# First tile's branches in another order, its scan cut into quarters, and the weight casts dealt anew

**Trace summary.** How to read it: one execution, slowest core, us unless ns; L and a number is a source line. 1 busy time by engine, 2 the same in 40 slices (tenths; PEclk the granted TensorE clock), 3 DMA queues, 4 the chain that set the end, 5 groups by cost and what they waited for, 6 DMA issues and landing times.

```text
span 1505.3 us, 29299 instructions; the slowest of 8 cores (1486.7 to 1505.3 us)
## 1 busy us (share of the span) xinstructions
PE 1227.7 (82%) x10368; PEld 951.6 (63%) x10368; DVE 751.1 (50%) x1530; ACT 626.1 (42%) x1327; POOL 371.9 (25%) x472
## 2 busy tenths in 40 slices
PE   2989966719786899899959997998688989959993
PEld 0566634517674777668837775786466767837782
DVE  6766785382227452643455538335444372245513
ACT  3644423403353454334534543245366433344531
POOL 0769530541314000034320000344000013430003
PEclk9999977859897999989969998999799999969997
DMA  8796947458993999353313333433132343313331
GB/s 178 125 133 91 138 81 169 113 70 125 185 183 113 165 197 178 136 197 140 113 47 128 117 112 132 184 110 130 46 124 96 100 153 147 99 56 114 131 135 61
DMA packets 39774, 190.12 MB, mean 126 GB/s; under 512 B 9040, under 2 KB 9936, under 8 KB 25936
## 3 DMA queue, kind: packets, MB, share of 16 engines
q1 hardware_dynamic: 25984, 143.68, 28.7%
q0 software_dynamic: 13648, 44.57, 21.8%
HBM read 223.56 MB, written 39.65 MB: 175 GB/s over the span
## 4 chain that ended last, share of the span: by engine, by line
PE 55%; DVE 15%; issue 11%; ACT 6%; POOL 6%; DMA 5%; DVEq 0%; ACTq 0%; POOLq 0%; SPq 0%
PE ps L546 43%; ACT s_arena L1334 2%; DVE s_arena L1922 2%; DVE s_arena L1914 2%; PE ps L591 2%; PE ps L866 2%; DVE s_arena L1812 2%; POOL s_arena L2111 2%; DMA s_arena<-wsrc 2%; PE ps L613 2%; DMA s_wB<-wbf 2%; PE ps L864 1%; DMA s_wA<-wbf 1%; POOL s_arena L2018 1%; POOL s_arena L2019 1%
## 5 line engine op out<-in xcount | busy, mean ns | idle before, releaser
L546 PE MATMUL ps<-s_arena,s_wA 128*128 128x260 bf16 (+1 forms) x6784 | 846.8, 283 | 130.5 <-DVE s_arena L1914 43.8
L546 PEld LDWEIGHTS ps<-s_arena,s_wA 128*128 128x128 bf16 x6784 | 666.9, 100 | 285.6 <-issue 166.1
L2111 POOL TENSOR_TENSOR s_arena<-s_arena 128x520 f32<-128x520 f32 (+1 forms) x64 | 103.1, 1642 | 649.9 <-DVE s_arena L1846 649.9
L1854 DVE SCALAR_TENSOR_TENSOR s_arena<-s_arena,ps 128x520 f32<-128x520 f32 (+1 forms) x96 | 66.9, 697 | 213.7 <-ACT s_arena L1215 112.0
L1922 DVE SCALAR_TENSOR_TENSOR s_arena<-s_arena,s_prm 128x520 f32<-128x520 f32 (+1 forms) x88 | 67.2, 764 | 180.9 <-ACT s_ahist L1339 180.9
L1215 ACT ACTIVATE s_arena<-ps,s_hbias 128x520 f32<-128x520 f32 (+1 forms) x96 | 66.6, 696 | 191.5 <-PE ps L546 191.5
L1846 DVE SCALAR_TENSOR_TENSOR s_arena<-s_arena,s_prm,s_rstd 128x520 f32<-128x520 f32 (+1 forms) x64 | 81.5, 1320 | 99.2 <-ACT s_rstd L1084 98.7
L1322 ACT COPY s_arena<-s_ahist 128x2 f32<-128x2 f32 x132 | 21.1, 191 | 210.9 <-PE ps L546 209.2
L1061 ACT ACTIVATE s_sq<-s_arena 128x520 bf16<-128x520 f32 (+1 forms) x120 | 74.4, 634 | 20.6 <-POOL s_arena L2111 9.9
L1334 ACT ACTIVATE s_arena<-ps,s_prm 128x520 f32<-128x520 f32 (+1 forms) x132 | 81.2, 658 | 0.0
L1366 ACT COPY s_arena<-ps 128x520 f32<-128x520 f32 (+1 forms) x32 | 19.0, 594 | 133.0 <-PE ps L546 133.0
(11 more groups left out here) (240 smaller groups left out, 1561.3 us busy)
## 6 DMA issues: line engine op xcount, KB each, us to landing
s_wA<-wbf SPq DMA_DIRECT2D x84, 1024.0 KB, 5.0
s_wA<-wbf SPq DMA_DIRECT2D x32, 704.0 KB, 4.3
wbf<-wsrc POOLq DMA_DIRECT2D x21, 1024.0 KB, 21.5
s_wA<-xpre POOLq DMA_DIRECT2D x12, 1024.0 KB, 12.0
s_wB<-wbf SPq DMA_DIRECT2D x20, 512.0 KB, 6.4
s_arena<-xT SPq DMA_DIRECT2D x3, 2080.0 KB, 11.2
yT<-s_arena SPq DMA_DIRECT2D x3, 2080.0 KB, 7.3
wbf<-wsrc POOLq DMA_DIRECT2D x8, 704.0 KB, 39.2
```

The source lines that it names most:

```text
L546: ins = pe.matmul(ap[:, hf, 0:hn], lh, rh[:, hf * hn:(hf + 1) * hn], start=kc == 0, stop=kc == kcn - 1)
L1854: v.scalar_tensor_tensor(out=halves(dst, t), in0=halves(tA[:, ot % 4, :], t), scalar=1.0, in1=ap[:, :, 0:hn], op0=ALU.add, op1=ALU.mult).t ...
L2111: po_.tensor_tensor(out=x[:, ot, 0:n], in0=x[:, ot, 0:n], in1=tf[:, u % 3, 0:n], op=ALU.add).then_inc(s_x2, 1)
```

**Starting point.**

| what | value |
|---|---|
| median of 3 runs | 1511.41 us (1508.83 to 1517.12) |
| the profiled execution: its time / span of its slowest core | 1506.84 / 1505.3 us |
| spans of the eight cores | 1486.7 to 1505.3 us |
| busy over the span: PE, DVE, ACT, POOL | 82%, 50%, 42%, 25% |
| mean granted TensorE clock of that core | 0.906 |
| casts, `wbf<-wsrc`, 1 MB: number, median issue to landing | 21, 21.5 us |
| pooling output (L1703): begins, takes | 332.82 us, 1.43 us |
| `product` (L1854), mean | 697 ns |
| PE idle before the first group of branch 1 / before the first group of branch 0 | ends at 334.50 / 401.38 us |
| PE waiting for a load into wA, 470 to 640 us | 1.8 us, once |

**Computes.**

```python
h = rmsnorm(x, g_pre1)
z = h @ w_in                       # 512 S5 | 256 pooling | 256 memory queries
y_ssm = gelu(s5_scan(z[..., :512]))              # complex diagonal state space, scan over time
y_ssm = y_ssm * sigmoid(y_ssm @ w_glu + b_glu)
y_pool = multiscale_pool(z[..., 512:768]) @ w_pool * pool_scale
y_mem = memory_attention(z[..., 768:], mk, mv)   # 4 heads, 256 memory tokens
gates = sigmoid(h @ w_gate + b_gate)             # 3 x 1024
merged = gates[0] * (y_ssm @ w_br_ssm) + gates[1] * (y_pool @ w_br_pool) + gates[2] * (y_mem @ w_br_mem)
x = x + rmsnorm(merged @ w_out)
x = x + rmsnorm(conv_ffn(rmsnorm(x)))            # w_ffn_up, depthwise conv, gelu * gate, w_ffn_down
```

**Change tried.** For the first tile alone the branches are taken in the order 2, 1, 0 instead of 1, 2, 0, with the S5 columns and the GLU after both; weights are cast and used in that order. The tanh of branch 2 goes to `tA0`, in the buffer of the second tile's input, whose load waits for it. VectorE's `turn_inputs` and `states` are cut into three steps each, with attention outputs between them, and the scan is done in eight quarters (four of each 33-chunk part), one after each product of branch 2. The products of branch 1 fall between the three steps of `states` and behind them. Two casts are issued just ahead of the joining of the blocks' states, where one was issued just behind it, and ten instead of eleven in the feed-forward part; four wait for branch 2's groups instead of branch 1's.

```diff
@@ -79,11 +79,12 @@
...
 TILE_UNITS = ["gate10", "brp", "gate11", "gate20", "brm", "glu", "gate21", "gate00", "brs0", "gate01", "brs1", "out0", "out1"]
+FIRST_UNITS = ["gate20", "brm", "gate21", "gate10", "brp", "gate11", "glu", "gate00", "brs0", "gate01", "brs1", "out0", "out1"]
 UP_UNITS = [f"up{q}" for q in range(11)]
...
 CASTS_AT = (0, 0, 2, 1, 1, 1, 1, 1, 1, 1, 0, 0)
-CAST_ORDER = ["in0", "in1"] + TILE_UNITS + UP_UNITS + DOWN_UNITS
+CAST_ORDER = ["in0", "in1"] + FIRST_UNITS + UP_UNITS + DOWN_UNITS
@@ -124,7 +125,7 @@
...
     for j in range(nmain):
-        uses += TILE_UNITS
+        uses += TILE_UNITS if j else FIRST_UNITS
         if j + 1 < nmain:
@@ -218,6 +219,7 @@
...
     tA = regf(0, 4, NMAX)
+    tA0 = x1F[:, 0:4 * NMAX].rearrange("p (k w) -> p k w", k=4)
     m2T = m2F.rearrange("p (a b) -> p a b", a=8)
@@ -443,7 +445,7 @@
...
         for ot in range(8):
-            tf_use(("b2", j, ot), "ma", s_ma)
+            tf_use(("b2" if j else "b1", j, ot), "ma", s_ma)
         for ot in range(8):
@@ -900,23 +902,40 @@
...
-            wg = weights("gate10")
-            wb = weights("brp")
             if j == 0:
-                pool_mm(t)
-            for tl in range(2):
-                freed(pe, ("pool", j, tl))
-            gate_branch(t, 1, 0, wg, wb, 2, 1024, ypT, after=dn_tail if j else None)
-            wg = weights("gate11")
-            gate_branch(t, 1, 4, wg, wb, 2, 1024, ypT, beside=lambda ot: s5_rows(t, ot - 4))
-            wg = weights("gate20")
-            wb = weights("brm")
-            for h in range(4):
-                freed(pe, ("o", j, h))
-            gate_branch(t, 2, 0, wg, wb, 2, 1024, ymT, beside=lambda ot: s5_columns(t, ot) if ot < 2 else None)
-            glu(t)
-            wg = weights("gate21")
-            gate_branch(t, 2, 4, wg, wb, 2, 1024, ymT)
+                wg = weights("gate20")
+                wb = weights("brm")
+                for h in range(4):
+                    freed(pe, ("o", j, h))
+                gate_branch(t, 2, 0, wg, wb, 2, 1024, ymT)
+                wg = weights("gate21")
+                gate_branch(t, 2, 4, wg, wb, 2, 1024, ymT, beside=lambda ot: pool_mm(t) if ot == 6 else None)
+                wg = weights("gate10")
+                wb = weights("brp")
+                for tl in range(2):
+                    freed(pe, ("pool", j, tl))
+                gate_branch(t, 1, 0, wg, wb, 2, 1024, ypT)
+                wg = weights("gate11")
+                gate_branch(t, 1, 4, wg, wb, 2, 1024, ypT, beside=lambda ot: s5_rows(t, ot - 4))
+                s5_columns(t, 0)
+                s5_columns(t, 1)
+                glu(t)
+            else:
+                wg = weights("gate10")
+                wb = weights("brp")
+                for tl in range(2):
+                    freed(pe, ("pool", j, tl))
+                gate_branch(t, 1, 0, wg, wb, 2, 1024, ypT, after=dn_tail)
+                wg = weights("gate11")
+                gate_branch(t, 1, 4, wg, wb, 2, 1024, ypT, beside=lambda ot: s5_rows(t, ot - 4))
+                wg = weights("gate20")
+                wb = weights("brm")
+                for h in range(4):
+                    freed(pe, ("o", j, h))
+                gate_branch(t, 2, 0, wg, wb, 2, 1024, ymT, beside=lambda ot: s5_columns(t, ot) if ot < 2 else None)
+                glu(t)
+                wg = weights("gate21")
+                gate_branch(t, 2, 4, wg, wb, 2, 1024, ymT)
             more = j + 1 < NM
@@ -1212,13 +1231,21 @@
...
             ring_free(t, br, ot)
-            ac.activation(out=halves(tA[:, ot % 4, :], t), in_=ap[:, :, 0:t["hn"]], func=AF.Tanh, scale=0.5,
+            dst = tA0 if j == 0 and br == 2 else tA
+            ac.activation(out=halves(dst[:, ot % 4, :], t), in_=ap[:, :, 0:t["hn"]], func=AF.Tanh, scale=0.5,
                           bias=hbias[:, br * 8 + ot:br * 8 + ot + 1]).then_inc(fr, 1)
...
             j = t["j"]
-            if br == 1 and ot < 4:
+            if j == 0 and br == 2:
+                if ot >= 4:
+                    freed(ac, ("b", j, 2, ot - 4))
+            elif j == 0 and br == 0 and ot < 4:
+                ac.wait_ge(s_yss, ot + 1)
+            elif j == 0 and ot >= 4:
+                freed(ac, ("b", j, br, ot - 4))
+            elif br == 1 and ot < 4:
                 ac.wait_ge(s_df, j + 1)
@@ -1249,21 +1276,29 @@
...
+            if j == 0:
+                for ot in range(8):
+                    tanh_gate(t, 2, ot)
             for ot in range(8):
...
                     chunk_gelu(ot - 4)
-            for ot in range(4):
-                tanh_gate(t, 2, ot)
-                if ot < 2:
-                    chunk_columns(ot)
+            if j == 0:
+                chunk_columns(0)
+                chunk_columns(1)
+            else:
+                for ot in range(4):
+                    tanh_gate(t, 2, ot)
+                    if ot < 2:
+                        chunk_columns(ot)
             for ot in range(4):
                 ap, fr = full_wait(ac, ("glu", j, ot))
-                freed(ac, ("b", j, 2, ot))
+                freed(ac, ("b", j, 2, ot) if j else ("b", j, 1, ot + 4))
                 ac.activation(out=halves(tA[:, ot, :], t), in_=ap[:, :, 0:hn], func=AF.Tanh,
                               bias=hbias[:, 24 + ot:25 + ot]).then_inc(fr, 1)
-            for ot in range(4, 8):
-                tanh_gate(t, 2, ot)
+            if j:
+                for ot in range(4, 8):
+                    tanh_gate(t, 2, ot)
             more = j + 1 < NM
@@ -1756,8 +1791,19 @@
...
                                        scalar=1.0, op=ALU.mult).then_inc(fr, 1)
+            if j == 0:
+                attended(t, 0)
+                turn_cross(t)
+                attended(t, 1)
+                attended(t, 2)
+                turn_scale(t)
+                attended(t, 3)
+                turn_add(t)
+                return
             attended(t, 0)
-            turn_inputs(t)
+            turn_cross(t)
+            turn_scale(t)
+            turn_add(t)
             attended(t, 1)
@@ -1765,7 +1811,9 @@
...
             attended(t, 3)
-            states(t)
+            states_real(t)
+            states_cross(t)
+            states_out(t)
@@ -1775,8 +1823,8 @@
...
-        def turn_inputs(t):
-            j, ncn = t["j"], t["nc"]
+        def turn_cross(t):
+            j = t["j"]
             if j == 0:
@@ -1785,20 +1833,25 @@
...
             v.wait_ge(s_dv, m)
...
+        def turn_scale(t):
             for (sid, a, b, first) in scan_parts(t):
...
             v.wait_ge(s_dv, m)
...
+        def turn_add(t):
+            ncn = t["nc"]
             v.tensor_tensor(out=scA[:, :, 0, 0:ncn], in0=scA[:, :, 0, 0:ncn], in1=scB[:, :, 0, 0:ncn], op=ALU.add)
...
-        def decay(t, pt):
+        def decay(t, pt, g0=0, g1=16):
             sid, a, b, first = pt
...
                 v.wait_ge(s_const["sst"], 16)
-            if not first:
+            if not first and g0 == 0:
                 end = scB[:, :, :, a - 1]
@@ -1806,7 +1859,7 @@
...
                 v.wait_ge(s_dv, m)
-            for g in range(16):
+            for g in range(g0, g1):
                 for r in range(2):
@@ -1814,14 +1867,17 @@
...
-        def states(t):
-            j = t["j"]
+        def states_real(t):
             for (sid, a, b, first) in scan_parts(t):
...
             v.wait_ge(s_dv, m)
...
+        def states_cross(t):
             for (sid, a, b, first) in scan_parts(t):
...
             v.wait_ge(s_dv, m)
...
+        def states_out(t):
             for sg in t["segs"]:
@@ -1850,22 +1906,34 @@
...
             ap, fr = full_wait(v, ("b", j, br, ot))
-            dst = m2T[:, ot, :] if br == 1 else tf_place((f"b{br}", j, ot))
-            v.scalar_tensor_tensor(out=halves(dst, t), in0=halves(tA[:, ot % 4, :], t), scalar=1.0, in1=ap[:, :, 0:hn],
+            dst = m2T[:, ot, :] if br == (1 if j else 2) else tf_place((f"b{br}", j, ot))
+            gate = tA0 if j == 0 and br == 2 else tA
+            v.scalar_tensor_tensor(out=halves(dst, t), in0=halves(gate[:, ot % 4, :], t), scalar=1.0, in1=ap[:, :, 0:hn],
                                    op0=ALU.add, op1=ALU.mult).then_inc(fr, 1)
...
             if j == 0:
-                yp_out(t)
-            if j:
+                parts = scan_parts(t)
+                for ot in range(8):
+                    product(t, 2, ot)
+                    decay(t, parts[ot // 4], ot % 4 * 4, ot % 4 * 4 + 4)
+                    if ot == 6:
+                        yp_out(t)
+                states_real(t)
+                product(t, 1, 0)
+                states_cross(t)
+                product(t, 1, 1)
+                states_out(t)
+                for ot in range(2, 8):
+                    product(t, 1, ot)
+            else:
                 resid_scale(mains[j - 1], "dn", 0)
-            for ot in range(8):
-                if j:
+                for ot in range(8):
                     if ot < 7:
...
```

(27 more changed lines are left out.)

**Estimate beforehand.** The prediction took VectorE, with its two scans, to bound the first tile's gate-branch stretch. It summed 23 us and up to 3 more, less 8, to about 16 us net: 1495 us, range 1484 to 1509.

**Effect.** Faster: a run takes 1.3% less time than it did.

| | before | after |
|---|---|---|
| first measurement: median (range) | 1511.22 us (1508.83 to 1517.12) | 1494.72 us (1487.17 to 1597.17) |
| ratio, 95% interval | | 0.9868 [0.9831, 0.9905] |
| second measurement, another chip: median (range) | 1508.06 us (1502.38 to 1559.41) | 1484.36 us (1480.80 to 1485.02) |
| ratio, 95% interval | | 0.9843 [0.9806, 0.9880] |
| profiled execution: time / span of its slowest core | 1506.84 / 1505.3 us (core 4) | 1488.67 / 1487.1 us (core 3) |

The two ends of the ranges at 1597 and 1559 us are disturbed executions, which the ratios leave out but the medians count. The change is clearly faster, by 1.3% and 1.6%: 20 and 24 us.

What follows compares the result with a forecast made beforehand.

Steps and rivals of the forecast that it cites:

- Memory branch near 305 us, because it needs only the attention outputs.: First tile's gate branches: TensorE starts the memory branch near 305 us instead of 334.5, needing only the attention outputs.
- Each step carries a quarter scan and a product, so the branch ends near 331 and the states come 9 us later.: Memory branch, first tile: eight steps of about 2.6 us plus waits, ending near 331; states near 342, about 9 later.
- The GLU has no other matmuls beside it any more.: First tile, before the third branch: columns, GLU and its product are bare, some 12 us with TensorE partly idle.
- The third branch starts 23 us earlier, with up to 3 us more at its second load.: First tile's third branch: can begin near 378 instead of running from 401.4; 23 us, up to 3 more at second load.
- Both loads into wB are asked for earlier, 9.6 us and up to 3 more.: S5 branch's weights, first tile: earlier requests remove the first load's 9.6 us wait and up to 3 of the second.
- "I take off 8 us" for casts and loads behind 340 us.: Behind 340 us: DMA engines have no room (share 1.03), casts and loads share them; 8 us of the gain comes back.
- The opposite end.: Up to the down projection: casts set the pace, lead waited away at later loads, bare GLU costs; 1515 us, slower 0.07.

**Why the prediction came out right.**

The forecast was 1495 us, from 23 us saved in the first tile and up to 3 more at a second load, less 8 us given back. The first measurement gave 1494.72 us, the second 1484.36. The direction and the mechanism held; that the first number fits to the microsecond is luck, as one term was wrong and a condition of the chip hid the error.

**The main cause.** Before, TensorE stood 38.4 us in three waits (for an attention output, for the pooling on GpSimd, for the pooling output) while VectorE turned the first tile's scan inputs, scanned and formed the states, and 12.8 us in two waits for the S5 branch's weights. With the memory branch first, the first sum is 14.9 us (7.2 + 2.8 + 3.2 + 1.7 on core 4) and the second is nothing; 5.6 us of waits around the GLU are new. Counted from the scan inputs' first matmul, the S5 branch, the third and last, ends at 119.8 instead of 141.2 us, and the kernel's last VectorE work ends 22 to 24 us earlier. With the old order kept and only the loads freed (the second tile's input asked for at 287 us, a free buffer for the second S5 weights) that branch ended 12.1 us earlier: so more than half of the gain can be had by the loads alone, and 9.3 us needs the order of the work.

**Memory branch near 305 us, because it needs only the attention outputs.** Right. It began at 300.22 us on core 4, 17.6 us after the scan inputs, where the forecast had 17.2.

**Each step carries a quarter scan and a product, so the branch ends near 331 and the states come 9 us later.** Right in kind, a little short. The quarters took 1.5 to 2.8 us, the last product began 43.9 us after the scan inputs on core 4 (forecast 43), and the states came 12.7 us later than before (forecast 9). With the scan in one piece ahead of the products the kernel took 1490.44 us instead of 1484.36: the quarters are worth 6 us, by one 11.27 us wait that they break up.

**The GLU has no other matmuls beside it any more.** Right: from the last S5 row to the third branch's start 13.1 us pass on core 4 (forecast some 12), with waits of 1.4, 1.1 and 3.1 us, and the GLU itself takes 6.14 us where it took 3.73, with the granted clock at 0.67 in that stretch. The GLU's product stands only 0.8 us earlier than before. That the gain shows only behind it is no contradiction: before, four groups of the memory branch and the load's wait still followed.

**The third branch starts 23 us earlier, with up to 3 us more at its second load.** A little too much: on core 4 its first group came 21.7 us earlier, counted from the scan inputs, in the median of the cores its first product 17.5 and its last 21.4 us. The forecast had no term for matmuls at the lower clock level; TensorE's busy time in the stretch rose from 90.1 to 96.8 us.

**Both loads into wB are asked for earlier, 9.6 us and up to 3 more.** Right. The first and second weights of the S5 branch are asked for at 327.77 and 358.45 us instead of 366.89 and 392.23 on core 4 (5 us of it is the prefix), since the new order gives up the memory and pooling branches' buffers before the S5 branch instead of right at it. What the prediction didn't see is that the first of them isn't a wait for this load alone. It shares the queue and the moment with the second tile's input, 2 MB: with that input put behind the weights the kernel before took 1511.44 against 1508.06 us, no gain, the wait having moved to the squares of that input (7.5 us). With the input put early, into the hole at 289 us, it took 1500.22 against 1507.69 us, ratio 0.9944 [0.9910, 0.9977].

**"I take off 8 us" for casts and loads behind 340 us.** This is the step that failed: nothing was given back, the term was 0. The lead was 21.4 us at the end of the third branch, 22.0 and 22.7 at the second tile's first product and 22.3 and 23.5 at the end in the two profiles, and the wait for weights ahead of the down projection was 0.7 us (1.8 before). The DMA share before the change was 0.78 between 340 and 360 us and near 1 only from 360 us on, so the reading "none behind 340" was too strict; after it the share is near 1 from 320 us on. In front of that there was room, and the new order used it: the shares of the windows 300 to 320 and 320 to 340 us rose from 0.40 and 0.56 to 0.69 and 1.02, and the four casts that wait for the first branch's groups were issued at 316 to 326 us where they had been at 342 to 367. The casts did get slower. These are the casts of 1 MB that core 4 issued between 280 and 420 us, with the median time to landing, before and after:

```profile
wbf<-wsrc POOLq DMA_DIRECT2D x10, 1024.0 KB, 25.6
wbf<-wsrc POOLq DMA_DIRECT2D x11, 1024.0 KB, 57.2
```

But TensorE hardly waited for what they bring (0.7 us), so their delay cost next to nothing. With two of the changed cast points put back the kernel took 1482.79 against 1484.36 us, no difference beyond the noise. That the earlier issue is what saved the 8 us is argued from the traces; no run isolates it.

**Why 1494.72 nevertheless.** Two things hid the error. In the profiled execution of the first measurement four cores ran their prefix at a granted clock of 0.81 between 100 and 200 us and reached the first tile's scan inputs at 291.9 to 296.3 us, the other four at 282.6 to 287.0; the slowest core was one of the four, and in each of the four executions some cores had a mean clock of 0.78 to 0.90 where the others had 0.91 to 0.93. And 1494.72 is the middle of 1488.67 and 1500.76 us only because an execution of 1597.17 us counts in the median; without it the median is 1488.67. On the second chip, where in the profile all eight cores had 0.97 to 0.99 there, the same kernel took 1484.36 us. The change's own worth is 20 to 23 us (on that chip 1480.8 to 1485.0 us, against 1502.4 to 1505.2 us for the executions of the kernel before in which no core had a lower mean clock), as the traces' 21.4 to 23.5 say. The forecast of 16 us net was too small by 4 to 7 us: 8 taken off without need, less what the 23 to 26 us were too large.

**The opposite end.** The prediction's way to a slower kernel, the lead waited away at later loads, didn't show: in the two profiles of the changed kernel no core waited more than 1.4 us in all for loads into wA between 440 and 660 us.

**What to carry to other kernels.**

Where an engine waits for a long serial piece of work on another, look for the part of the stage that needs only the early outputs, and cut the serial piece so that its consumers get through between the cuts; but count what the new order does to buffers too: here the loads were asked for 29 to 34 us sooner, counted from the stage's start, and freeing the loads alone gave more than half of the gain. Moving one transfer behind another in a full stretch moved the wait (no gain); moving it into an earlier hole removed it (10 us). And don't take a full DMA stretch for a cost by itself: here the casts' landing went from 26 to 57 us and TensorE waited 0.7 us for weights, as the casts were released earlier; that their weights were not needed yet is read from this small wait. Last, before a number is called a hit, look at the clock of every core: in the first profile of the changed kernel the cores at the lower clock spanned up to 1487.1 us and the others at most 1473.0, a difference over half as large as the gain.

**What the runs showed of the hardware.**

The granted clock has more than two levels in these records: beside 1.00 and 0.50 (2.4 and 1.2 GHz) there is 0.8125. In the first profile after the change cores 2, 3, 6 and 7, in the kernel before with the later input cores 6 and 7, and in the one with both loads freed cores 2 and 3, stood at it for 116 us in the prefix, with shorter pieces around, and reached the first tile's scan inputs at 292 to 296 us, where the rest had 282 to 289. In the kernel before with the later input the same two cores fell to it again for 51 and 72 us between 428 and 578 us, in the first tile's feed-forward part. The other five profiles had none. It came with either order and, in these profiles, always in pairs of neighbouring cores. The Trainium skill, in "TensorE: Matmul & The Clock Gate", the part on the clock gate, tells of a limiter at 13/16 of the clock that takes a whole die at once. The level agrees (0.8125); the reach doesn't in these profiles: here two cores of a die had it and the other two didn't, and the measurement decides. In single executions without a trace all four cores of one die had the lower mean clock (the kernel before once took 1512.07 us with 0.894 to 0.897 on cores 4 to 7), so a whole die is not ruled out.

The same 2 MB input took 12.9 us to land when asked for at 289 us, 26.6 us at 366, and 34.4 us behind other loads, the DMA engines full with casts and loads in the last two. The Trainium skill's "DMA: Bandwidth & Descriptors", on queues and rings, says that each DMA engine takes turns between the queues that it has work for, packet by packet. With that rule the trace agrees: in the 26.6 us from issue to landing the packets of the casts' queue took 0.55 of the engines' time and those of the loads' queue 0.47, so the load wasn't held until the casts were through, it only got slower.

After waits of a few us the matmuls ran at the lower of the clock's two main levels. Sixteen of them took 3.62 us against 1.95 after 14.19 us of waiting before the change, and 3.62 us after 3.10 us (with the GLU's own short waits ahead) after it; after the 9.64 us ahead of the third branch before the change they took 3.30 us.
